# Banded attention turned round, and masked scores computed on row halves of the array

**Profiler page.** One profiled execution on the slowest core, in us unless ns is written; L12 is line 12 of the kernel. 1 busy time (PEld: TensorE's weight loads), 2 busy tenths in 40 slices (PEclk: granted clock), 3 DMA queues, 4 the chain that ended last, 5 costly groups with the idle time before them and its releaser, 6 DMA issues.

```text
span 540.0 us, 8533 instructions; the slowest of 8 cores (532.3 to 540.0 us)
## 1 busy us (share of the span) xinstructions
PE 519.8 (96%) x2579; PEld 429.1 (79%) x2579; DVE 309.5 (57%) x495; ACT 267.2 (49%) x489; POOL 80.5 (15%) x113
## 2 busy tenths in 40 slices
PE   5998999999999999999899999989999999999995
PEld 5886888888888888887587888868888888888884
DVE  3688757544543442255877786847556574458414
ACT  4768335652551222223677766746628356157421
POOL 1025332331221122100012222100000000000001
PEclk8899899999999999999999999989999999999999
DMA  7978325344211111100200087819777676666712
GB/s 215 303 194 299 136 85 166 115 129 120 85 45 44 45 44 45 63 26 8 70 1 2 1 225 247 232 42 300 208 195 182 185 189 183 193 164 190 193 40 78
DMA packets 36613, 71.43 MB, mean 132 GB/s; under 512 B 4181, under 2 KB 7765, under 8 KB 36570
## 3 DMA queue, kind: packets, MB, share of 16 engines
q1 hardware_dynamic: 36570, 70.89, 45.0%
HBM read 69.83 MB, written 1.05 MB: 131 GB/s over the span
## 4 chain that ended last, share of the span: by engine, by line
PE 84%; DVE 5%; DMA 4%; issue 3%; ACT 2%; SPq 1%; DVEq 0%; POOLq 0%; ACTq 0%; POOL 0%
PE ps L1370 24%; PE ps L1372 23%; PE ps L1371 23%; PE ps L1538 3%; PE ps L1511 3%; DMA ring_raw<-w_gu 2%; PE ps L1415 1%; PE ps L1522 1%; DVE wkv_lo L993 1%; PE ps L1476 1%; DMA xt_raw<-xt 1%; DMA wkv_raw<-w_vd 1%; PE ps L1453 1%; DVE probs_b L1133 1%; PE ps L1509 1%
## 5 line engine op out<-in xcount | busy, mean ns | idle before, releaser
L1370 PE MATMUL ps<-wkv_hi,xt_hi 128*128 128x512 f32 x256 | 103.2, 403 | 2.2 <-DVE wkv_lo L993 2.2
L1372 PE MATMUL ps<-wkv_hi,xt_lo 128*128 128x512 f32 x256 | 100.4, 392 | 0.0
L1371 PE MATMUL ps<-wkv_lo,xt_hi 128*128 128x512 f32 x256 | 100.0, 391 | 0.0
L1159 DVE SCALAR_TENSOR_TENSOR ring_lo<-ring_raw,columns,ring_hi 128x512 fp32r<-128x512 f32 x96 | 66.5, 749 | 14.8 <-ACT ring_hi L792 14.7
L1370 PE MATMUL ps<-ring_hi,h_hi 128*128 128x512 f32 x176 | 69.4, 394 | 1.9 <-DVE ring_lo L1159 1.9
L1055 DVE TENSOR_TENSOR keys<-ps,keys 64x512 fp32r<-64x512 f32 x32 | 22.1, 690 | 83.9 <-ACT keys L715 83.7
L1372 PE MATMUL ps<-ring_hi,h_lo 128*128 128x512 f32 x176 | 69.0, 392 | 0.0
L792 ACT ACTIVATE ring_hi<-ring_raw,columns 128x512 fp32r<-128x512 f32 x96 | 62.7, 723 | 12.5 <-DMA ring_raw<-w_gu 11.6
L1371 PE MATMUL ps<-ring_lo,h_hi 128*128 128x512 f32 x176 | 68.8, 391 | 0.0
L1370 PEld LDWEIGHTS ps<-wkv_hi,xt_hi 128*128 128x128 f32 x256 | 48.2, 188 | 13.0 <-issue 3.6
L1372 PEld LDWEIGHTS ps<-wkv_hi,xt_lo 128*128 128x128 f32 x256 | 48.2, 188 | 10.5
(11 more groups left out here) (167 smaller groups left out, 885.9 us busy)
## 6 DMA issues: line engine op xcount, KB each, us to landing
ring_raw<-w_gu SPq DMA_DIRECT2D x88, 256.0 KB, 3.7
ring_raw<-w_down SPq DMA_DIRECT2D x44, 256.0 KB, 3.8
xn_sb<-xn SPq DMA_DIRECT2D x17, 512.0 KB, 5.4
xt_raw<-xt SPq DMA_DIRECT2D x14, 512.0 KB, 3.3
ring_raw<-w_out SPq DMA_DIRECT2D x12, 256.0 KB, 8.2
own_raw<-w_dq SPq DMA_DIRECT2D x8, 256.0 KB, 8.0
own_raw<-w_qa SPq DMA_DIRECT2D x8, 256.0 KB, 8.4
wkv_raw<-w_kd SPq DMA_DIRECT2D x8, 256.0 KB, 5.5
```

The source lines that it names most:

```text
L1159: dve.scalar_tensor_tensor(lo, raw, gain, hi.bitcast(F32), ALU.mult, ALU.subtract).then_inc(tail_split, 1)
L1370: pe.matmul(to, a_hi, b_hi, start=first, stop=False)
L1371: pe.matmul(to, a_hi, b_lo, start=False, stop=False)
L1372: return pe.matmul(to, a_lo, b_hi, start=False, stop=last)
```

**Old kernel.**

| what | value |
|---|---|
| time, median of 3 | 541.5 us (540.18 to 541.6) |
| profiled execution, its own time | 541.52 us |
| its span, slowest core | 540.0 us (cores 532.3 to 540.0) |
| TensorE busy | 519.8 us, 96% of the span |
| VectorE, ScalarE, GpSimd busy | 309.5, 267.2, 80.5 us |
| TensorE's share of the chain that ended last | 84% |

**Reference program.**

```
def swa_sink_attention(q, k, v, sinks):        # 8 query heads, 2 kv heads, window 128 in chunks of 64
    scores = einsum('bncugd,bnmud->bnugcm', qb, kb) * HEAD_DIM ** -0.5
    scores = where(valid, scores, NEG)
    p = softmax(concatenate([scores, sink], -1), -1)[..., :-1]
    return einsum('bnugcm,bnmud->bncugd', p, vb).reshape(b, s, hq * d)

def diff_attention(q, k, v, lam, subln_g, lambda_init):   # 4 heads, two maps each, 2048 keys
    sc = einsum('bhqd,bhkd->bhqk', qi, kt) * HEAD_DIM ** -0.5
    sc = where(key_chunk[None, :] <= q_chunk[:, None], sc, NEG)
    p = softmax(sc, -1).reshape(b, h, 2, Q_BLOCK, s)
    o = einsum('bhqk,bhkv->bhqv', p[:, :, 0] - lam * p[:, :, 1], vt)
    return rms_norm(o, subln_g) * (1.0 - lambda_init)

mixed = concatenate([out_a, out_b], -1) @ w_out
x = x + rms_norm(mixed, norm_mix_post)         # then a SwiGLU of width 2816
```

**Patch.** The banded attention: the two kv heads' scores are issued in alternation, on rows 0 to 63 and rows 64 to 127; the probabilities are divided by their sum ahead of the transposes, on VectorE, in the step that was empty; the product with the values has the values as the stationary operand, 64 columns wide, and 512 queries of four heads moving, so that its result is already transposed, and the eight transposes of `swa_out` are gone (the rows of `w_out` are reordered on the host to fit). The differential attention: in tiles with an odd `pos // 4` the key's high and low parts lie in exchanged row halves; in a masked unit the mask's rows exist in both halves, and mask and first pass run on 64 rows, in alternation for the unit's two banks, the first pass with the high-by-high product alone (the low-by-low product is left out there). Unmasked units have their four matmuls as before.

```diff
+def hi_rows(pos):
+    return slice(HD, P) if pos // 4 % 2 else slice(0, HD)
...
+            def swa_norm_of(s):
                 dve.wait_ge(swa_read, 2 * GROUP * s + GROUP)
                 dve.wait_ge(swa_gap_done, s + 1)
                 swa_wait(dve.tensor_tensor(swa_sums[:, :], swa_sums[:, :], swa_gap[:, :], ALU.add))
                 swa_wait(dve.reciprocal(swa_recip[:, :], swa_sums[:, :]))
+                for g in range(GROUP):
+                    of = slice(swa_heads(g)[1], swa_heads(g)[1] + 2)
+                    dve.tensor_tensor(swa_probs[:, of, :], swa_probs[:, of, :],
+                                      swa_recip[:, of].unsqueeze(2).broadcast_to([P, 2, 2 * P]), ALU.mult)\
+                        .then_inc(swa_normed, 1)
...
+            def swa_scores(s, first):
...
                 for e in range(2):
                     for n, tile in enumerate((2, s)):
-                        last = pe.matmul(ps[:, swa_bank(s, g), (2 * e + n) * P:(2 * e + n + 1) * P],
-                                         swa_qt[rows, h % GROUP + e, s, :],
-                                         swa_kt[rows, tile, :], start=True, stop=True)
+                        for g in (first, first + 1):
+                            u, h = swa_heads(g)
+                            rows = slice(u * HD, (u + 1) * HD)
+                            last = pe.matmul(ps[:, swa_bank(s, g), (2 * e + n) * P:(2 * e + n + 1) * P],
+                                             swa_qt[rows, h % GROUP + e, s, :],
+                                             swa_kt[rows, tile, :], start=True, stop=True)
...
             def swa_turn(s, g):
-                pe.wait_ge(swa_read, 2 * GROUP * s + GROUP)
+                pe.wait_ge(swa_normed, GROUP * s + g + 1)
...
             def swa_attend(s):
-                for g in range(GROUP):
-                    u, first = swa_heads(g)
-                    for e in range(2):
-                        h = first + e
-                        for n, tile in enumerate((2, s)):
-                            last = pe.matmul(ps[:, swa_bank(s, 2 * GROUP), h * HD:(h + 1) * HD], swa_pt[:, g, 2 * e + n, :],
-                                             swa_v[:, tile, u * HD:(u + 1) * HD], start=(n == 0), stop=(n == 1))
+                for n, tile in enumerate((2, s)):
+                    for u in range(2):
+                        of = slice(u * HD, (u + 1) * HD)
+                        last = pe.matmul(ps[of, swa_bank(s, 2 * GROUP), :], swa_v[:, tile, of],
+                                         swa_pt[:, u, n, :, :].rearrange("p h q -> p (h q)"), start=(n == 0), stop=(n == 1))
...
-            def mix_turn(s):
...
-                for a in range(4):
-                    last = pe.transpose(ps[:, TURN_BANK, a * P:(a + 1) * P], swa_out[:, s, a * P:(a + 1) * P], ident[:, :])
-                last.then_inc(mix_turned, 1)
...
             def score(k, unit, m, half_):
+                def pass_of(n, a, rows, start, stop):
+                    return pe.matmul(ps[:, b + n, :].rearrange("p (a n) -> p a n", n=P), qs[rows, s, a, 2 * head + m, :],
+                                     keys[rows, pos + 4 * n:pos + 4 * n + 4, 2 * head + m, :], start=start, stop=stop)
+
+                if masked:
+                    for n in range(2):
+                        pe.matmul(ps[:, b + n, :], mask_rows[halves[n], 2 * s + n, :], mask_keys[halves[n], :],
+                                  start=True, stop=False)
+                    for n in range(2):
+                        pass_of(n, n, halves[n], False, False)
+                else:
+                    for n in range(2):
+                        pass_of(n, n, slice(0, P), True, False)
                 for n in range(2):
...
-                    if masked:
-                        pe.matmul(ps[:, b + n, :], mask_rows[:, 2 * s + n, :], mask_keys[:, :], start=True, stop=False)
-                    for a in range(2):
-                        last = pe.matmul(ps[:, b + n, :].rearrange("p (a n) -> p a n", n=P), qs[:, s, a, 2 * head + m, :],
-                                         keys[:, pos:pos + 4, 2 * head + m, :], start=(a == 0 and not masked), stop=(a == 1))
+                    last = pass_of(n, 1 - n, slice(0, P), False, True)
```

More of the change, by code:

```diff
@@ L62 @@
 OWN_RING = 12
-CONSTS = 2
+CONSTS = 3
 COLUMNS = 2 * KC + SH + 1
@@ L118, in pieces_of, with lo_rows @@
     return [(first + 3, 0, S // 2)]
+def hi_rows(pos):
+    return slice(HD, P) if pos // 4 % 2 else slice(0, HD)
+def lo_rows(pos):
+    return slice(0, HD) if pos // 4 % 2 else slice(HD, P)
 def score_turn(unit):
@@ L236, in build_program @@
     swa_probs = sb("swa_probs", [P, SH, 2 * P], 102 * KB)
-    swa_pt = sb("swa_pt", [P, GROUP, 4, P], 110 * KB)
+    swa_pt = sb("swa_pt", [P, 2, 2, GROUP, P], 110 * KB)
     swa_kt = sb("swa_kt", [P, 3, P], 118 * KB)
@@ L300, in build_program @@
     q_lo_copied = sem("q_lo_copied")
-    swa_mask_loaded, swa_scored, swa_masked, swa_step = sem("swa_mask_loaded"), sem("swa_scored"), sem("swa_masked"), sem("swa_step")
+    swa_mask_loaded, swa_scored, swa_normed, swa_step = sem("swa_mask_loaded"), sem("swa_scored"), sem("swa_normed"), sem("swa_step")
     swa_bias_ready, swa_read, swa_gap_done = sem("swa_bias_ready"), sem("swa_read"), sem("swa_gap_done")
@@ L304, in build_program @@
     lam_step = sem("lam_step")
-    mix_turned, mix_hi_done, mix_split = sem("mix_turned"), sem("mix_hi_done"), sem("mix_split")
+    mix_hi_done, mix_split = sem("mix_hi_done"), sem("mix_split")
     scored, topped, bias_ready, exped = sem("scored"), sem("topped"), sem("bias_ready"), sem("exped")
@@ L520, in _ @@
             sp.dma_start(lam_in[:, :, :], lambdas_in.rearrange("p (n d) -> p n d", n=4)).then_inc(consts_loaded, 16)
-            sp.dma_start(masks_raw[0:5, :], masks_in).then_inc(consts_loaded, 16)
+            for row in (0, HD):
+                sp.dma_start(masks_raw[row:row + 5, :], masks_in).then_inc(consts_loaded, 16)
             load_xn(3)
@@ L540, in _ @@
             load_tail(2)
-            sp.wait_ge(mix_turned, 2)
+            sp.wait_ge(mix_split, 2)
             load_tail(3)
@@ L647, in _ @@
                     pool.wait_ge(consts_loaded, 16 * CONSTS)
-                    pool.tensor_copy(mask_keys[0:5, :], masks_raw[0:5, 0:HT]).then_inc(masks_made, 1)
-                    pool.tensor_copy(mask_rows[0:5, :, :], masks_raw[0:5, HT:].rearrange("p (a n) -> p a n", n=P))\
-                        .then_inc(masks_made, 1)
+                    for row in (0, HD):
+                        of = slice(row, row + 5)
+                        pool.wait_ge(rstd_ready, squares_beside(i)[-1] + 1)
+                        pool.tensor_copy(mask_keys[of, :], masks_raw[of, 0:HT]).then_inc(masks_made, 1)
+                        pool.wait_ge(masks_made, 2 * (row // HD) + 1)
+                        pool.tensor_copy(mask_rows[of, :, :], masks_raw[of, HT:].rearrange("p (a n) -> p a n", n=P))\
+                            .then_inc(masks_made, 1)
+                        pool.wait_ge(masks_made, 2 * (row // HD) + 2)
                     pool.tensor_scalar(sub_col[:, :], sub_col[:, :], 1.0 - LAMBDA_INIT, 1.0, ALU.mult, ALU.mult)\
@@ L714, in hi_k @@
                 for e in range(2):
-                    last = act.activation(keys[0:HD, POS[i], e::2, :], src[e * HD:(e + 1) * HD], ACT.Copy)
+                    last = act.activation(keys[hi_rows(POS[i]), POS[i], e::2, :], src[e * HD:(e + 1) * HD], ACT.Copy)
                 last.then_inc(turned_hi, 1)
@@ L736, in swa_exp @@
                     act.wait_ge(swa_turned, GROUP)
-                    act.wait_ge(swa_o_read, 1)
                 for e in range(2):
@@ L749, in swa_copy @@
                     act.wait_ge(swa_attended, 1)
-                act.activation(swa_pt[:, g], ps[:, swa_bank(s, GROUP + g), :].rearrange("p (a n) -> p a n", n=P), ACT.Copy)\
+                u, j = g % 2, g // 2 * 2
+                act.activation(swa_pt[:, u, :, j:j + 2, :].rearrange("p n e q -> p e n q"),
+                               ps[:, swa_bank(s, GROUP + g), :].rearrange("p (e n q) -> p e n q", e=2, n=2), ACT.Copy)\
                     .then_inc(swa_read, 1)
             def mix_hi_of(s):
-                act.wait_ge(mix_turned, s + 1)
-                act.activation(mix_hi[:, s, 0:4, :], ps[:, TURN_BANK, :].rearrange("p (a n) -> p a n", n=P), ACT.Copy)\
+                act.wait_ge(v_projected, TILES - 1 + s)
+                act.wait_ge(swa_o_read, s + 1)
+                act.activation(mix_hi[:, s, 0:4, :], swa_out[:, s, :].rearrange("p (a n) -> p a n", n=P), ACT.Copy)\
                     .then_inc(mix_hi_done, 1)
@@ L1054, in lo_k @@
                 for e in range(2):
-                    last = dve.tensor_tensor(keys[HD:P, POS[i], e::2, :], src[e * HD:(e + 1) * HD],
-                                             keys[0:HD, POS[i], e::2, :].bitcast(F32), ALU.subtract)
```

(73 more changed lines are left out.)

**Predicted.** TensorE was taken to bound the kernel where the change acts. Savings of 2.5 + 2.8 + 1.1 + 3.3 = 9.7 us, less 1.2 for waits, gave 8.5 us off: 533.0 us, range 527.5 to 539.5.

**Outcome.** New time over old: 0.990, so faster.

| kernel | median | range of runs |
|---|---|---|
| before | 540.84 us | 539.78 to 541.6 |
| changed | 535.43 us | 534.63 to 535.81 |

The ratio is 0.990, with a 95% interval of 0.9876 to 0.9924: 5.4 us less.

The account below looks back on a forecast made before the run.

Parts of the forecast that it names:

- TensorE bounds the projections with the banded steps between them, so time taken from it there comes off one for one: Banded attention's stretch: TensorE is busy for all of the 80 us, so time taken from it shortens the stretch one for one.
- Scores in alternation on both row halves save 2.5 us: Banded attention: four score groups of 1.64 us, 6.6 us in all, partly run side by side, saving 2.5 us, not 3.3.
- The product with the values, turned round onto column halves, saves 2.8 us: Banded attention: the product with the values, about 3.6 us twice, takes about 2.1 us side by side, 2.8 us off.
- The eight transposes of the banded result save 1.1 us: Banded attention: the transposes of swa_out go, 0.6 us twice, saving 1.1 us.
- Less 1.2 us for waits on the scaled probabilities: Taken off the 9.7 us sum of savings: 1.2 us for waits on the scaled probabilities.
- The masked units bring 3.3 us net: 7.3 us, less 2 for shape changes, less 2 for VectorE's pace: Differential attention: two of six matmuls hidden save 0.46 us in each of 16 units; after both deductions 3.3 us are left.
- The change of shape: Masked units: each change of array shape costs 0.1 us, perhaps twice a unit, 2 us off the masked saving.
- The pace of the other engines: Differential attention: about 2 us of the masked saving go to VectorE's pace.
- The strongest way to the other side, halves that do not overlap: Only the 1.1 us of transposes is saved, 32 shape changes cost 3 us: about 543.5 us; slower was given 0.06.

**Why the prediction was right in direction and too large.**

The kernel took 535.4 us against 540.8 before, 5.4 us less. The forecast was 533.0 us with 527.5 to 539.5 as the range, a gain of 8.5 us. The main cause of the measured gain is the banded attention: with that part alone the kernel took 556.9 us where the kernel before took 562.6, and the whole change took 557.1 beside them. The masked score units, from which the forecast took 3.3 of its 8.5 us, brought nothing. The time lies inside the range because the range, a gain of 2 to 14 us, is wide enough to hold a masked part that brings nothing. That the banded terms add up to nearly what was measured is partly luck, as two wrong ones of about 1 us cancel: the transposes, and a wait that did not come.

*TensorE bounds the projections with the banded steps between them, so time taken from it there comes off one for one.* Right. It was busy for 79.99 of 80 us after the change too. The shorter steps add up to 5.4 us, the banded part alone measured 5.7, and the first score of the differential attention came 5.9 us earlier in the mean of the eight cores.

*Scores in alternation on both row halves save 2.5 us.* Right, a little less: 2.2 us, four groups at 1.09 instead of 1.64 us.

*The product with the values, turned round onto column halves, saves 2.8 us.* Right, a little more: 3.2 us, 1.87 instead of 3.48 us, twice.

*The eight transposes of the banded result save 1.1 us.* Wrong. They had cost 0.8 us by the distances of the starts; the forecast took a row's duration of 0.60 us, which overlaps what follows. And nothing of it was gained: they lay ahead of waits. With the banded part alone, which has no such transposes, the time from the first score to the first transpose of probabilities was 27.6 us on all eight cores, as before, and TensorE waited for the exponentials for 1.66 us where it had waited for 1.22, and for 0.3 us in a place where it had not waited.

*Less 1.2 us for waits on the scaled probabilities.* Wrong, and a mistake on the safe side: no such wait appeared. With it and the transposes the forecast had 5.2 us for the banded part, near the 5.7 measured, because the two mistakes cancel.

*The masked units bring 3.3 us net: 7.3 us, less 2 for shape changes, less 2 for VectorE's pace.* This is the step that failed. The masked part alone took 563.6 us where the kernel before took 562.6. Three things were mis-sized or missing:

- The change of shape. It was put at 0.1 us, perhaps twice a unit, and at 2 us in all, though 32 changes of 0.1 us are 3.2. Measured: about 0.15 us each, 4.8 us in all; a masked unit fell from 1.38 to 1.22 us from start to start, 16 times 0.16 or 2.6 us on TensorE, not 5.3. The Trainium skill, TensorEngine Tiling (Array Packing), Key Properties, says that changing the tiling mode drains the engine; the trace agrees, with full-height weights that follow 0.34 us after the last 64-row ones.
- The pace of the other engines, put at 2 us without a row for it. With the clock kept full by useless transposes in TensorE's waits (see the next point), the 2.6 us became 1.2 us of time: 0.7 us from the first transpose of probabilities to the last score (48.1 to 47.4) and 0.5 us from the first score to that transpose (27.6 to 27.1). More was hardly to be had. With the mask products left out altogether, which takes 0.46 us from each of 16 units and changes no shape, the two parts took 47.1 and 26.9 us, 1.7 us less together, where TensorE's matmuls would have given 7.4. TensorE was idle for 4.3 us of the 47.1, against 1.0 of 48.1 in the kernel before. So the 3.3 us were out of reach whatever a change of shape costs. The forecast did say that this part is bound by TensorE only until VectorE and the waits set the pace, but the busy times it named, 37.6 of 40 us against 32.6, do not tell how soon that is. A unit passes from TensorE to VectorE's maximum to ScalarE's exponential and back, and the likely reason, argued and not tested, is that the rest of this round does not shrink with the matmul.
- The clock, which the forecast did not have. TensorE already waited for 1.2 and 1.4 us at the end of the first wave of scores. With shorter units and without the transposes it waits for 1.8 and 1.5 us with less work between, is busy for 2.66 of 6 us instead of 3.39 on core 0, and its granted clock falls from 2.4 to 1.2 GHz on every core, for some 3 us on three of them and some 7 us on five. With the masked part alone it fell on five cores of eight, with the banded part alone on none. Filling the two waits with 26 useless transposes kept the clock at 1.00 on all eight cores and made the kernel 1.6 us faster in the medians (555.57 against 557.13 us beside each other); the part from the first transpose of probabilities to the last score fell to 47.4 us from 48.2 to 49.6. The fall thus took back 0.8 to 2.2 us by core, where the masked part had won 1.2. The Trainium skill, TensorE: Matmul & The Clock Gate, What's actually happening, calls half rate the default state that activity releases; this case agrees, the clock being lost in or after the waits and back at 1.00 with the engine busy (by 262 us on core 0).

*The strongest way to the other side, halves that do not overlap.* Did not occur: both kinds of halves, 64 rows and 64 columns, ran side by side.

What stays open: the masked part alone came out 1 us above the kernel before, in executions that spread from 561.5 to 569.8 us, while the mean span of cores 0 to 3 was 552.0 us against 552.6. So it brings nothing like the 2.5 us that its matmuls give up, and whether it costs or gains some tenths is not settled. The two savings in the banded attention were not run one without the other; their shares come from the distances in the traces. Why some cores lose the clock and others keep it after the same work is open too.

**What to carry to other kernels.**

Where three engines hand a unit round, cost the shortening of one of them by leaving its work out in a run, and not by the difference of busy shares: here 7.4 us of matmuls were worth 1.7 us. The same holds for work that lies just ahead of a wait, as the transposes did: 0.8 us of them were worth nothing. Before TensorE's work is shortened beside a wait, look at what it does in the microseconds around that wait: the shorter work can cost the full clock, and useless transposes in the wait can be worth as much as the matmuls saved (1.6 us here). Work on parts of the array pays where it comes in long runs of one shape (the banded attention), and little where every unit changes the shape twice and other engines are close behind.

**What the runs showed of the hardware.**

- Two matmuls on different row halves, writing different PSUM banks, ran side by side: 16 records of 128 columns took 1.09 us instead of 1.64. Two on different column halves, writing different partitions of one bank, did as well: 8 records of 512 columns, 0.59 us each, in 1.87 us, with weight loads two and two, 0.43 us apart. The two records of a 32-bit product still come one after the other.
- A change between 64-row and full shape cost about 0.15 us in a masked unit (1.41 us with three changes after its first matmul, 1.12 with one).
- The granted clock fell to 0.50 on eight of eight cores of the changed kernel, in two executions, for some 3 us on some cores and some 7 us on the others, and on no core of the kernel before or with the banded part alone. What TensorE did just before does not settle it: with the masked part alone, core 0 was busy for 2.98 of the 6 us ahead of its first transpose of probabilities and lost the clock, core 5 was busy for 2.99 and kept it.
- Transposes of the identity kept it up: 1.00 on eight of eight cores with 26 of them in the waits, beside the masked units, from full clock. The Trainium skill, TensorE: Matmul & The Clock Gate, Part 4: PE-mode transpose, says that transposes do not count as activity in the same way; here they were enough, and the measurement decides for this case.
